# An encoder layer on one core: row scale and bias table without DRAM copies, and a new order around the first and last expert tile

## The diff under test

The row scale no longer goes through DRAM: after the first x projection TensorE multiplies its column, broadcast over 128 columns, with the identity, and ScalarE takes the scale and its square out of two banks. The 128-fold copy of the bias table is left out too: the shifted table is read straight from the 8 rows, with its rows in reverse order, so q is turned by a matmul with the reversed identity in place of a transpose, and the attention output is turned back in the same way. In the first expert tile ScalarE takes out the turned tokens before the fourth ple product. For the last expert tile the turn of its activation moves from the middle of the previous down projection to behind the late one-hots, without its own buffer; on ScalarE and VectorE its split moves behind the loop, the last y behind a ple square, and the order of the gate's weight splits and of x3's split changes. A down projection waits for both halves of the previous y at once.

```diff
-C_ID, C_DESC, C_D16, C_THR = 0, 128, 132, 148
+C_ID, C_J, C_DESC, C_D16, C_THR = 0, 128, 256, 260, 276
 C_T = C_THR + LEVELS + 1
...
     c[:, C_ID:C_ID + P] = np.eye(P)
+    c[:, C_J:C_J + P] = np.eye(P)[::-1]
     c[:, C_DESC:C_DESC + 4] = [4, 3, 2, 1]
...
     bias_dram = nc.dram_tensor("bias_table", (MAPS, REL), F32, kind="Internal").ap()
-    scale_dram = nc.dram_tensor("row_scale", (TILES, P), F32, kind="Internal").ap()
-    bias_rows = nc.dram_tensor("bias_rows", (MAPS, P, REL), F32, kind="Internal").ap()
     h2_dram = nc.dram_tensor("h2_rows", (TOK, D), F32, kind="Internal").ap()
...
         actT = [sb(f"moe_actT{i}", [P, 2, P], F32R, "R1", 1024 * i) for i in range(2)]
-        actT_last = [sb(f"moe_last_actT{i}", [P, 2, P], F32R, "R2", 1024 * i) for i in range(2)]
         act_first = sb("moe_first_actT", [P, 2, P], F32, "R1", 1024)
...
         a_lam = sem("act_lambda_exp")
-        rs_ld, a_b, b_st = sem("row_scale_loaded"), sem("act_row_scale2"), sem("bias_stored")
+        pe_b, a_b, b_st = sem("pe_bias"), sem("act_bias"), sem("bias_stored")
         toep_ld = [sem(f"toep_loaded{i}") for i in range(HEADS)]
...
-                src = bass.AP(bias_rows.tensor, 2 * h * P * REL + P,
-                              [[REL - 1, P], [P * REL, 2], [1, GW]])
+                src = bass.AP(bias_dram.tensor, 2 * h * REL + 1,
+                              [[1, P], [REL, 2], [1, GW]])
                 sp.dma_start(toep[h][:], src).then_inc(toep_ld[h], 16)
...
                     sp.dma_start(bias_dram, bias_sb[:]).then_inc(b_st, 16)
-                    sp.wait_ge(g_xr, 2)
-                    with nc.allow_non_contiguous_dma(reason="one value of a token"):
-                        sp.dma_start(scale_dram.rearrange("i p -> p i"), x_rstd[:]).then_inc(b_st, 16)
-                if u == 10:
-                    sp.wait_ge(b_st, 32)
-                    for q in range(2):
-                        sp.dma_start(rs[q][:], bass.AP(scale_dram.tensor, q * SEQS[0], [[0, P], [1, SEQS[q]]])
-                                     ).then_inc(rs_ld, 16)
-                    sp.dma_start(bias_rows, bass.AP(bias_dram.tensor, 0, [[REL, MAPS], [0, P], [1, REL]])
-                                 ).then_inc(b_st, 16)
                 if u == 20:
...
                         sp.dma_start(y_dram[j * TOK:j * TOK + P], zeros).then_inc(late_ld, 16)
-                    sp.wait_ge(b_st, 48)
+                    sp.wait_ge(b_st, 16)
                     sp.wait_ge(a_xq, TILES)
...
                     elif b == X_B and i == 1:
-                        act.wait_ge(rs_ld, 32)
-                        for q in range(2):
-                            act.activation(rs2[q][:], rs[q][:], ACT.Square).then_inc(a_b, 1)
+                        act.wait_ge(pe_b, 1)
+                        for func, dst in ((ACT.Square, rs2), (ACT.Copy, rs)):
+                            for q in range(2):
+                                act.activation(dst[q][:], bank[3 + q][:, 0:SEQS[q]], func).then_inc(a_b, 1)
                     elif b in (Q_B, K_B):
...
-            def out_actT_hi(a):
-                return act.activation(a[0][:], bank[3][:, 0:DE].rearrange("p (k t) -> p k t", k=2),
+            def out_actT_hi():
+                return act.activation(actT[0][:], bank[3][:, 0:DE].rearrange("p (k t) -> p k t", k=2),
                                       ACT.Copy)
...
                 act.wait_ge(pe_aT2, t)
-                out_actT_hi(actT_last if t == LAST else actT).then_inc(a_aT2, 1)
+                out_actT_hi().then_inc(a_aT2, 1)
...
-            ple_out(4)
             for half in range(2):
...
                 out_xT_hi(half).then_inc(lp_axt, 1)
+            ple_out(4)
             ple_out(5, (0,))
...
                 moe_hi((t, 5))
-                if t == LAST:
-                    actT_hi(LAST)
                 if t + 2 <= LAST:
...
                            ACT.Copy).then_inc(a_late, 1)
+            actT_hi(LAST)
             for g in range(2):
                 moe_hi((LAST + 1, g))
+            ple_square(3)
             y_out(LAST)
-            ple_square(3)
             for g in range(2, 4):
...
                 if i == 0:
-                    dve.wait_ge(rs_ld, 32)
-                    dve.wait_ge(a_b, 2)
+                    dve.wait_ge(a_b, 4)
                 dve.wait_ge(acc_free[i % 3], i // 3 + 1)
...
                 if i == 0:
-                    dve.wait_ge(b_st, 48)
+                    dve.wait_ge(b_st, 16)
                 if sample:
...
-            def out_actT_lo(a):
-                return dve.tensor_tensor(a[1][:], bank[3][:, 0:DE].rearrange("p (k t) -> p k t", k=2),
-                                         f(a[0][:]), ALU.subtract)
+            def out_actT_lo():
+                return dve.tensor_tensor(actT[1][:], bank[3][:, 0:DE].rearrange("p (k t) -> p k t", k=2),
+                                         f(actT[0][:]), ALU.subtract)
...
                 dve.wait_ge(a_aT2, t)
-                out_actT_lo(actT_last if t == LAST else actT).then_inc(d_aT2, 1)
+                out_actT_lo().then_inc(d_aT2, 1)
...
                     xT_lo(t + 1)
-                else:
-                    actT_lo(LAST)
                 moe_lo((t, 5))
...
+            actT_lo(LAST)
             x3_first(0)
             x3_first(1)
-            for g in range(3):
+            moe_lo((LAST + 1, 0))
+            x3T_lo(0, (0,))
+            for g in range(1, 3):
                 moe_lo((LAST + 1, g))
-            x3T_lo(0, (0,))
-            moe_lo((LAST + 1, 3))
             x3T_lo(0, (1,))
-            for g in range(4, FIN_UNITS):
+            for g in range(3, FIN_UNITS):
                 moe_lo((LAST + 1, g))
...
+            def turn_back(out, src, inc):
+
+
+                for q in range(4):
+                    ins = pe.matmul(out[:, q * P:(q + 1) * P], src[:, q * P:(q + 1) * P],
+                                    cst[:, C_J:C_J + P], start=True, stop=True)
+                ins.then_inc(inc, 1)
+
             def t_bank(m):
...
                     pe.wait_ge(t_free[m % 4], m // 4)
+                elif m == 0:
+                    pe.wait_ge(a_b, 4)
                 return bank[3 + m % 4]
...
                     project(b, i, range(KD))
+                    if n == TILES * X_B:
+                        pe.wait_ge(g_xr, 2)
+                        pe.wait_ge(acc_free[0], 2)
+                        pe.wait_ge(acc_free[1], 2)
+                        for t in range(TILES):
+                            ins = pe.matmul(bank[3 + t // PROMPT_TILES][:, tk(t % PROMPT_TILES)],
+                                            x_rstd[:, t:t + 1].broadcast_to([P, P]), ident,
+                                            start=True, stop=True)
+                        ins.then_inc(pe_b, 1)
                     pb, pi = divmod(n - 1, TILES)
...
                         pe.wait_ge(acc_free[(n - 1) % 3], (n - 1) // 3 + 1)
-                        turn(out, src, 4, pe_t)
+                        if pb == Q_B:
+                            turn_back(out, src, pe_t)
+                        else:
+                            turn(out, src, 4, pe_t)
...
                 pe.wait_ge(d_on, i + 1)
-                turn(bank[7], o_tok[i % 3], 4, pe_ot)
+                turn_back(bank[7], o_tok[i % 3], pe_ot)
...
-            def down_half(half, slot, a):
+            def down_half(half, slot):
                 w = W[:, slot]
                 for k in range(2):
-                    ins = three(bank[4 + half][:], a[0][:, k], a[1][:, k], w[:, 0, k], w[:, 1, k],
+                    ins = three(bank[4 + half][:], actT[0][:, k], actT[1][:, k], w[:, 0, k], w[:, 1, k],
                                 k == 0, k == 1)
...
                 pe.wait_ge(d_aT2, t - 1)
+                pe.wait_ge(a_y, 2 * (t - 1))
                 for half in range(2):
-                    pe.wait_ge(a_y, 2 * (t - 2) + half + 1)
                     unit_split(t, 4 + half)
-                    down_half(half, WSLOT[t, 4 + half], actT_last if t == LAST else actT).then_inc(pe_y, 1)
-                    if t == LAST - 1 and half == 0:
-                        turn_act(LAST)
+                    down_half(half, WSLOT[t, 4 + half]).then_inc(pe_y, 1)
...
             turn(bank[7], late_hot, 2, pe_late)
+            turn_act(LAST)
             down(LAST)
...
                     k = slice((4 * half + q) * P, (4 * half + q + 1) * P)
-                    pe.matmul(out[:, tk(q)], ga[1][:, k], ident, start=(q == 0), stop=False, is_transpose=True)
+                    pe.matmul(out[:, tk(q)], ga[1][:, k], ident, start=(q == 0), stop=False)
                     pe.matmul(out[:, tk(q)], yb[0][:, half, tk(q)], late_hotT[:, 0], start=False, stop=False)
```

## The computation

```python
h = rmsnorm(x, norm_mix)
q, k, v, b_g, c_g, xc = split(h @ w_in)          # six blocks of 512
q, k = rmsnorm(q, q_norm), rmsnorm(k, k_norm)    # heads of 64
s = q @ k.T / 8 + rel_bias[t5_bucket(k_pos - q_pos)]       # 8 maps
p = softmax(s)
a = p[map 0] - lam * p[map 1]                    # per head, 4 heads
o_att = rmsnorm(a @ v, attn_sub_norm) * (1 - lambda_init)
o_conv = b_g * short_conv3(c_g * xc, conv_w)
x = x + concat(o_att, o_conv) @ w_out
h = rmsnorm(x, norm_ffn)
# top group of 4, then the 2 best of its 4 experts; 16 experts of width 256
for e in range(16):
    gu = h @ w_gate_up[e]
    y = (silu(gu[:, :256]) * gu[:, 256:]) @ w_down[e]
    out = out + combine[:, e] * y
x = x + out
x = x + sigmoid(x @ w_ple_gate) * rmsnorm(p @ w_ple_proj, ple_norm)
```

## The kernel as it stood

| | |
|---|---|
| median of 3 runs | 606.72 us |
| time of the profiled execution | 606.79 us |
| span of its records | 605.0 us |
| PE (matmul) busy | 594.2 us, 98% |
| PEld (weight load) busy | 489.3 us, 81% |
| DVE (VectorE) busy | 419.2 us, 69% |
| ACT (ScalarE) busy | 329.2 us, 54% |
| DMA moved | 126.52 MB, mean 209 GB/s |
| granted TensorE clock in each of 40 slices | 9 tenths or more |

### Profiler output for the unedited kernel

The page is one execution under the profiler, slowest core; times in us unless marked ns, Lnnn a source line. Parts: engine busy times, 40 slices in busy tenths (PEclk is TensorE's granted clock), DMA queues, the critical chain, the costliest instruction groups (busy, mean ns, idle before and its releaser), DMA issues.

```text
span 605.0 us, 8714 instructions
## 1 busy us (share of the span) xinstructions
PE 594.2 (98%) x3152; PEld 489.3 (81%) x3152; DVE 419.2 (69%) x781; ACT 329.2 (54%) x595; POOL 67.6 (11%) x109
## 2 busy tenths in 40 slices
PE   8999999999999999999999999999999999999997
PEld 6887989888887777787877887778888888878886
DVE  5522984253543565646778789899999999778863
ACT  6841030231332675656556566789999998961211
POOL 0350000000000000100100113231221221210000
PEclk9999999999999999999999999999999999999999
DMA  8945827021212412213323677999999999785611
GB/s 334 388 50 177 316 112 275 22 84 35 75 65 71 182 54 87 71 69 106 97 79 122 251 272 246 387 353 413 409 411 411 412 411 387 288 293 217 228 39 66
DMA packets 39042, 126.52 MB, mean 209 GB/s; under 512 B 6448, under 2 KB 7472, under 8 KB 38968
## 3 DMA queue, kind: packets, MB, share of 16 engines
q1 hardware_dynamic: 33224, 112.97, 51.3%
q0 software_dynamic: 4896, 12.59, 5.4%
q10 hardware_dynamic: 880, 0.41, 0.2%
HBM read 113.33 MB, written 23.10 MB: 226 GB/s over the span
## 4 chain that ended last, share of the span: by engine, by line
PE 78%; DMA 8%; DVE 6%; ACT 2%; POOL 2%; issue 1%; SPq 1%; ACTq 0%; DVEq 0%; POOLq 0%
PE bank L507 19%; PE bank L509 18%; PE bank L508 18%; PE bank L1926 7%; PE bank L1943 3%; PE bank L537 3%; PE bank L1962 3%; PE bank L539 3%; PE bank L538 3%; DMA x_T<-in_xT 2%; DMA row_scale<-x_rstd 2%; POOL bias_sb L800 2%; PE bank L2236 1%; PE bank L2077 1%; DMA moe_rows<-moe_y,slot_row 1%
## 5 line engine op out<-in xcount | busy, mean ns | idle before, releaser
L502 DVE TENSOR_TENSOR w_split<-w_raw,w_split 128x1024 fp32r<-128x1024 f32 x33 | 40.5, 1231 | 21.6 <-ACT w_split L497 21.4
L507 PE MATMUL bank<-w_split,moe_xT 128*128 128x512 f32 x120 | 48.4, 404 | 0.7 <-DVE w_split L1697 0.7
L509 PE MATMUL bank<-w_split,moe_xT 128*128 128x512 f32 x120 | 47.0, 392 | 0.0
L508 PE MATMUL bank<-w_split,moe_xT 128*128 128x512 f32 x120 | 46.8, 390 | 0.0
L497 ACT ACTIVATE w_split<-w_raw 128x1024 fp32r<-128x1024 f32 x33 | 34.4, 1051 | 19.8 <-DMA w_raw<-in_w_in 19.7
L1017 ACT ACTIVATE sq_tmp<-bank 128x512 f32<-128x512 f32 x12 | 7.2, 599 | 69.3 <-PE bank L509 69.3
L984 ACT ACTIVATE s<-s,mn 128x512 f32<-128x512 f32 (+1 forms) x48 | 30.9, 645 | 19.9 <-DVE mn L1433 19.9
L507 PE MATMUL bank<-w_split,x3T 128*128 128x512 f32 (+1 forms) x104 | 39.5, 379 | 0.6 <-DVE x3T L1875 0.6
L486 DVE TENSOR_TENSOR w_split<-w_raw_more,w_split 128x1024 fp32r<-128x1024 f32 x32 | 38.0, 1217 | 2.7 <-ACT w_split L480 2.7
L509 PE MATMUL bank<-w_split,x3T 128*128 128x512 f32 (+1 forms) x104 | 38.8, 373 | 0.0
L508 PE MATMUL bank<-w_split,x3T 128*128 128x512 f32 (+1 forms) x104 | 38.8, 373 | 0.0
(11 more groups left out here) (321 smaller groups left out, 1589.0 us busy)
## 6 DMA issues: line engine op xcount, KB each, us to landing
w_raw<-in_w_moe SPq DMA_DIRECT2D x32, 512.0 KB, 16.7
w_raw_room<-in_w_moe SPq DMA_DIRECT2D x30, 512.0 KB, 17.7
w_raw_more<-in_w_moe SPq DMA_DIRECT2D x30, 512.0 KB, 17.6
w_raw<-in_w_in SPq DMA_DIRECT2D x23, 512.0 KB, 10.2
pick<-moe_rows SPq DMA_DIRECT2D x12, 512.0 KB, 5.7
bias_rows<-bias_table SPq DMA_DIRECT2D x1, 4096.0 KB
w_raw<-in_w_out SPq DMA_DIRECT2D x8, 512.0 KB, 3.5
toep<-bias_rows SPq DMA_DIRECT2D x4, 896.0 KB, 7.1
```

What stands on the lines that cost most here:

```text
L502: nc.vector.tensor_tensor(W[:, u % WS, 1], raw(u)[0], f(W[:, u % WS, 0]), ALU.subtract).then_inc(lo_done, 1)
L507: nc.tensor.matmul(out, hi, whi, start=first, stop=False)
L508: nc.tensor.matmul(out, lo, whi, start=False, stop=False)
L509: return nc.tensor.matmul(out, hi, wlo, start=False, stop=last)
```

## Measured

New time over old: 1.0102, so slower.

The kernel after took 612.52 us, the median of 20 runs, against 607.45 us for the kernel before beside it: a ratio of 1.0102 with a 95% interval of 1.0080 to 1.0126, or 4.9 to 7.7 us. The prediction was 609.0 us with a range up to 611.3. The kernel before itself ranged from 605.47 to 614.64 us in these runs; the ratio rests on many of them, while a single trace can be an ordinary microsecond or two off.

What follows compares the result with a forecast made beforehand. TensorE was taken to set the time, its matmuls covering 594.2 of 605.0 us. Front 0, first MoE tile +0.9 and last +1.4 summed to +2.3 us: 609.0 us predicted, range 607.0 to 611.3.

Steps and rivals of the forecast that it cites:

- the sign: Whole kernel: slower, by a sum of +2.3 us; slower by over 0.2% was given 0.71.
- nothing at the front: Front: 0.6 us gained from the u_T wait, 0.65 us for six more matmuls, turns costing the same; about zero.
- 0.9 us from the first expert tile: First MoE tile: TensorE waits for ScalarE's copy of gathered rows, behind two PSUM copies at 0.60 us; about +0.9 us.
- 1.4 us from the last: Last MoE tile: later down projection, last y about 1.6 us later, picks as late; +1.4 us in the end.
- the term that was put at nothing: Turns of q and o: plain matmul with reversed identity should cost what transposes cost, 275 against 271 ns.
- priced at 0.65 us: Front, row scale: six more 128x128 matmuls on TensorE at about 0.11 us each, 0.65 us.
- the 0.6 of the forecast: Front: TensorE's wait where a bank is released by u_T goes away, 0.6 us gained.
- start the last down projection 1.7 us later: Last MoE tile: activation turned after the late one-hots, down projection starts near 523.5, a gap of 1.7 us.
- the pick would come as late as the last y: Tail: last y leaves about 1.6 us later, and the picks, for which VectorE already waits 2.30 us, come as late.

## Afterwards

### Why the prediction had the sign right and the size and cause wrong

It forecast 609.0 us, 2.3 us slower, as the sum of nothing at the front, 0.9 us from the first expert tile and 1.4 us from the last. The kernel took 612.52 us, 4.9 to 7.7 us slower, and neither of those two terms is what was paid: in the trace they came to about 0.1 and 0.4 us. The cost lay in the term that was put at nothing, so that the sign came out right was luck.

**The main cause is the plain float32 matmul in place of a transpose.** On TensorE one transpose of 128x128 is one instruction in the trace, and one plain float32 matmul of the same shape is two. The change turns q and the attention output by plain matmuls, 48 calls, so 48 more instructions at about 0.11 us: matching the two traces, TensorE is 0.2 us ahead at the first turn of q (119.38 before, 119.17 after) and 5.1 us behind once the last turn of the output is done (339.46 and 344.55). In the kernel before, putting the plain form with the ordinary identity into these two turns, and nothing else, took 612.15 us, a ratio of 1.0071 (1.0038 to 1.0103). In the kernel after, setting the transpose flag on these two turns alone took 609.1 us, a ratio to before of 1.0029 in place of 1.0102.

**The step that failed** was that turning q and the attention output by a plain matmul costs what the transposes cost, 275 against 271 ns, and so adds nothing. It added 5.3 us. The two figures are means of one record, and they are right: it is 275 against 272 in the kernel after. But a mean says nothing of how many records a call makes, and the same two rows had it. The product of attention weights and v stood with x160, while the code calls it 16 x 4 + 8 x 2 = 80 times; the transposes of q and k stood with x48, for 12 x 4 = 48 calls. TensorE is busy 98% of the span, and all 48 further records were paid: with only the plain turns put into the kernel before, TensorE stood 5.3 us behind after the last turn of the output and still 5.3 at the last matmul.

The Trainium skill points the same way in "Perfetto Trace Analysis", section "Transposes": logical transposes should use the transpose operation rather than a standard matmul. The traces agree, with 24 records against 48 for the same turns. In "FP8 and Floating Point Precision", section "TensorE Precision Notes", the Trainium skill gives true FP32 four passes through the array. What the traces here show is two records per call, 0.11 us apart; whether a record is more than one pass is not shown by them.

**The row scale and the bias table come to about zero: right in sum, wrong in a term.** The six broadcast matmuls of the row scale were priced at 0.65 us; they are plain float32, so twelve records, and cost 1.2 us. The wait for u_T (the input of the convolution) that the row scale on chip removes gave 0.65 us, near the 0.6 of the forecast, and another 0.8 us came from smaller gaps, 0.35 of it the arrival of the row scale on ScalarE, which varied by itself: TensorE's wait there was 0.7 us before, 0.3 after, and 1.7 with the two turns set back to transposes. Taking out the 4 MB copy in DRAM moved little: with that copy kept and the plain turns put into the kernel before, TensorE passed the last turn of the output at 344.79 us, and after the change at 344.55.

**The first expert tile, +0.9 us: the wait was right, its cost was not.** The forecast had TensorE wait while ScalarE copies the ple product, and it does, 1.0 us in place of 0.2. But the weight split that held it 0.7 us a moment later in the kernel before no longer does: TensorE is 4.7 us behind ahead of these waits (373.36 against 368.62) and 4.9 behind them (377.48 against 372.60). The net is about 0.1 us. This tile's edits were not run alone.

**The last expert tile, +1.4 us: the gap was about right, its way to the end was not.** TensorE was forecast to start the last down projection 1.7 us later, and lost 1.5 us there (from 4.9 to 6.3 us behind). But in the kernel before it had waited 0.6 us for x3T (the turned tokens of the gate) and 1.0 us for the second pick, and both waits are gone: it leaves that pick 5.3 us behind, so about 0.4 of the 1.5 us stayed. The first pick's eight further records, 0.9 us, fell before these two waits and were taken up there too.

Forecast was that the pick would come as late as the last y. The last y did leave late, 6.2 us behind before (copied by 531.72 against 525.54). But the pick was issued only 5.5 us behind (537.67 against 532.13), and VectorE used it 5.3 us behind (543.58 against 538.25), straight out of its weight splits and with no wait for the data. The scatter of the last y landed less than 1 us behind the scatter ahead of it in both traces (532.05 and 531.13 before, 537.60 and 537.03 after), and that one was only 5.2 us later in going out (529.21 against 523.98): sending the last y later did not hold the pick back by as much.

With this tile's edits alone in the kernel before, the time was 606.51 us, a ratio of 0.9974 (0.9947 to 1.0000): no loss at all. Its last scatter went out 0.5 us later than before (526.79 against 526.31), and its pick 0.5 us earlier (531.61 against 532.13).

With the transpose flag on all the plain matmuls of the change, and everything else of it kept, the kernel took 607.37 us, a ratio of 1.0000 (0.9970 to 1.0031). So the orders, the gap and the bias reads together cost nothing that stands clear of the noise (the interval is about 1.8 us to either side), and the second records are the loss. Of them the turns of q and o are the proven part; what the row scale and the first pick add lies within the intervals.

### What to carry to other kernels

Before an operation is priced by a row of another one, divide the row's count by the calls in the code: a plain float32 matmul stood here with two records per call and a transpose with one, and the mean of a record hides that. On an engine that is busy 98% of the span, count added instructions first, and then ask of a gap which waits behind it can take it up: most of a gap of 1.5 us was given back within 20 us, since TensorE had waited at two later steps before, while 48 instructions of 0.11 us were all paid, and those two waits stayed (0.6 and 1.3 us with the plain turns alone). If rows must be reversed as they are turned, set the transpose flag on the permutation, which cost the same here as an ordinary transpose.

### What the hardware showed that was not expected

The transpose form takes the reversed identity as it takes the ordinary one: the rows came out reversed, at one record per call and 272 ns a record. The weight loads differ too: for q and the attention output, the load for a transposed 128x128 tile took 139 to 141 ns, and each of the two for a plain float32 matmul 191 to 192 ns, though the tile is the same.
